# Letting VectorE add 22 more of the gathered experts into x in a two-layer mixer kernel

## The chip, the cores and the metric

The kernel runs on one core of a Trainium2 chip. The metric is the device time of one launch in microseconds. Before the change it takes 1716.57 us (median of three runs, 1715.81 to 1717.68). All arithmetic is float32.

## The reference, cut to what matters

Two layers work on 256 tokens of width 1024. Each layer mixes tokens (a convolution, a stick-breaking attention, a state-space scan), attends to 256 memory rows, and ends with a lookup of experts ("PEER"): for each token 8 heads choose 16 experts each out of 16384, and

```
u_e = jnp.take(u_tab, expert, axis=0)
v_e = jnp.take(v_tab, expert, axis=0)
act = jax.nn.gelu(jnp.einsum('chkd,cd->chk', u_e, xc))
return jnp.einsum('chk,chkd->cd', gate * act, v_e)   # added to x
```

So each token needs 128 rows of 8 KB (a row of u and a row of v side by side), a dot product with each u, and a sum of the v weighted with gate times gelu(dot).

## The kernel before, in words

Tokens lie on the 128 partitions, so there are two chunks of tokens and, with two layers, four stages (ci = 0 to 3; stage 0 is layer 0 with the first chunk). Each stage has 128 "experts", one for each head and rank. They are numbered n = 0 to 511 through all stages: n 0 to 127 belong to stage 0, 256 to 383 to stage 2. One expert n is one gather of 1 MB (a row of 8 KB for each of the 128 tokens).

The path of expert n:

- GpSimd (queue POOL) issues the gather into slot n % 9 (lines 1039 to 1058). Ahead of it, it waits until the expert that used the slot before, n - 9, has been added (line 1054). GpSimd issues in order of n.
- VectorE (DVE) forms the dot product (`dot_of`, line 1897: one instruction and a small read of the accumulator).
- After an odd n, ScalarE (ACT) takes the gelu of the pair (line 1438) and VectorE multiplies it with the gate (`coefficients`, line 1918).
- If TAKER[n] is "tensor", ScalarE builds a diagonal matrix of the coefficients (`diagonal`, line 1425; four buffers in turn), and TensorE (PE) multiplies it with the v half of the slot and sums into two banks of PSUM (`add_expert`, lines 922 to 935: four matmuls of 128x512). The last one frees the slot (slot_used).
- If TAKER[n] is "vector", no diagonal and no matmul exist; VectorE does x = slot * coefficient + x in one instruction of 128x1024 (`add_slot`, lines 1906 to 1914), and that frees the slot (slot_added).

Before the change 33 of the 512 experts are of the second kind: none of n 64 to 103 and none of n 320 to 367.

The order on every engine is written out ahead of time by ticks. Tick G0 + n (G0 = 100) is the turn of expert n's dot product. Each engine's program is one loop over ticks. On VectorE (lines 1958 to 1978) a tick is: the dot product of n, then the addition of n - 2 if VectorE takes it, then the pieces of other work that are due ("strands"), then, for odd n, the coefficients of n - 1 and n. On TensorE the strands come first and then the addition of n - 2. Engines run in this order and wait where their input isn't there.

The strands are what the next stage needs. While experts 0 to 127 of stage 0 pass, stage 1 runs its mixing, its memory attention and its queries; VectorE also prepares the constants of layer 1's scan (`setup`, lines 1504 to 1577), in ticks 71 onward of stage 1, and the top-k routing of each coming head (`routes`, lines 1795 to 1890). At the end of the memory attention VectorE adds its result to x (line 1793), ScalarE forms the root of the mean square of x (`root_of_x`, lines 1082 to 1086), VectorE its reciprocal (line 1606) and the normed rows `htok`, which TensorE then transposes (line 795). For layer 1's memory keys (98 ticks after stage 1 begins) ScalarE squares the memory rows (line 1355) and takes their root (line 1356), VectorE the reciprocal (line 1626), ScalarE scales the rows (line 1361), and TensorE transposes them (line 893).

The weights of these stages come in blocks of 1 MB on SyncE's queue into a ring of three buffers (and some others), and each load waits until TensorE has finished with the block before it (lines 998 to 1010). They share the 16 DMA engines with the gathers.

Of the kernel before, what the change touches and what calls it, by code (L numbers as in the profile page):

```python
# [71 lines left out]
PER = PH * TOP  # L72
NST = L * NC
NG = NST * PER
# [43 lines left out]
def turned_anew(ci, h):  # L118
# [2 lines left out]


TAKER = ["vector" if (n < 16 or 104 <= n < 144) and n % 8 in (2, 4, 7)
         or n < NG - PER and 44 <= n % PER < 60 and n % 4 == 2 else "tensor" for n in range(NG)]

TAKEN = [TAKER[:n].count(TAKER[n]) for n in range(NG)]

# [1938 lines left out]
```

How the kernel before makes its waits and increments, by code:

```python
            def fill(b, name):  # L412
                if contents[b]:
                    eng.wait_ge(emptied[b], contents[b])
                turn[name] = (b, contents[b])
                contents[b] += 1
# [1 line left out]
            def read_out(name):  # L418
                b, n = turn[name]
                eng.wait_ge(emptied[b], n + 1)
# [1 line left out]
            def take(ci, what):  # L422
                l, c = divmod(ci, NC)
                if c and (l, what) in stays:
                    j = stays[l, what]
                    return home(spots[j][0]), j
                p = place(ci, what)
                j = len(order)
                spots.append((p, sum(p == q for q, _ in spots)))
                order.append((l, what))
                if c == 0 and what >= FIRST["wq"] and (what - FIRST["wq"] in KEPT[l]
                                                       or what - FIRST["wq"] not in HEADS[ci]):
                    stays[l, what] = j
                eng.wait_ge(loaded[p], 16 * (spots[j][1] + 1))
                return home(p), j
# [21 lines left out]
            def warm():  # L457
                eng.wait_ge(warm_ready, 1)
                for _ in range(WARM):
                    mm(bank[0][:, :], cands[:, 0:P], cands[:, :], start=True, stop=True)
# [1 line left out]
            def mix_lins(ci):  # L463
# [4 lines left out]
                yield at + 3  # L468
                if ci == 0:
                    eng.wait_ge(const_ok, CONSTS)
                eng.wait_ge(norm_diag, 2 * ci + 1)
# [478 lines left out]
            def full(name):  # L950
                b, n = turn[name]
                eng.wait_ge(filled[b], n + 1)
```

## Time and profile before

| | |
|---|---|
| median of 3 runs | 1716.57 us |
| the profiled execution | 1715.26 us |
| its span | 1713.3 us |
| TensorE matmul busy | 1583.6 us, 92% |
| VectorE busy | 1214.1 us, 71% |
| moved from HBM | 672.81 MB, 393 GB/s over the span |

Times within the profile are microseconds from the start of the span. In a row of the view by windows, "(x50)" is the number of instructions that started in the stretch, PEclk the granted clock of TensorE (1.00 is 2.4 GHz, 0.50 is 1.2 GHz), DMA share how busy the 16 DMA engines were, and GB/s what they moved. In a row of the timeline, "[3.05 <-DMA ...]" says that the engine stood idle for 3.05 us and what ended it.

### The profile page before, as it was taken

The numbers are of one execution on the slowest core, as the hardware profiler recorded it, in microseconds if no ns is written. First come the engines' busy times: TensorE is split into PE (matmuls) and PEld (weight loads), VectorE is DVE, ScalarE is ACT, GpSimd is POOL, SyncE is SP. The second block draws the span as 40 slices with busy tenths as digits, with TensorE's granted clock in tenths as the row PEclk, the third lists the DMA queues.
The fourth block names the chain that finished last, engine by engine and source line by source line (L and its number), as shares of the span: only waits on it lengthen the run. The fifth ranks groups of instructions, "written<-read, shape, count | busy, mean of one in ns | idle before, by whom it ended". The sixth has DMA issues, their size and how long they took to land.

```text
span 1713.3 us, 19636 instructions
## 1 busy us (share of the span) xinstructions
PE 1583.6 (92%) x6618; PEld 964.4 (56%) x6618; DVE 1214.1 (71%) x3359; ACT 608.6 (36%) x1461; POOL 588.6 (34%) x527
## 2 busy tenths in 40 slices
PE   9999899999999999998998889999999999777786
PEld 8877776546557777644645447544656554232232
DVE  7820699985887767997565677996666777677765
ACT  4143432553435133255232242254433223222222
POOL 0000343442334323344333342343333544333341
PEclk9999999999999999999999999999999999999999
DMA  9644899999999999999999999999999999999996
GB/s 387 247 162 182 321 419 421 414 419 420 421 419 400 412 423 415 420 421 422 421 422 421 421 421 420 413 397 398 421 413 412 421 421 422 421 422 422 421 421 271
DMA packets 93860, 675.16 MB, mean 394 GB/s; under 512 B 10408, under 2 KB 10688, under 8 KB 12224
## 3 DMA queue, kind: packets, MB, share of 16 engines
q0 software_dynamic: 73728, 536.90, 75.7%
q1 hardware_dynamic: 20032, 137.00, 19.7%
q8 instruction: 53, 0.87, 0.2%
q14 instruction: 47, 0.39, 0.1%
HBM read 672.81 MB, written 1.05 MB: 393 GB/s over the span
## 4 chain that ended last, share of the span: by engine, by line
PE 56%; DMA 27%; DVE 10%; ACT 5%; issue 2%; POOL 0%; SPq 0%; DVEq 0%; POOLq 0%
DMA slots<-expert_rows,expert 26%; PE bank L930 25%; PE bank L445 12%; PE bank L623 5%; DVE slots L1897 4%; PE bank L918 3%; PE bank L915 3%; ACT diag L1425 1%; PE bank L490 1%; PE bank L508 1%; DVE sg L1464 1%; PE bank L453 1%; DMA slots<-w_blocks 1%; PE bank L711 1%; PE bank L690 1%
## 5 line engine op out<-in xcount | busy, mean ns | idle before, releaser
L930 PE MATMUL bank<-slots,diag 128*128 128x512 f32 x1916 | 905.3, 609 | 109.3 <-ACT diag L1425 106.2
L1055 POOL DMA_INDIRECT slots<-expert_rows,expert x512 | 586.7, 1146 | 1099.6 <-PE bank L930 863.1
L1897 DVE CUSTOM_DVE_ANT_0 slots<-slots,htok 128x1024 f32<-128x1024 f32 x512 | 625.2, 1222 | 256.8 <-DMA slots<-expert_rows,expert 255.3
L930 PEld LDWEIGHTS bank<-slots,diag 128*128 128x128 f32 x1916 | 348.9, 193 | 516.1 <-issue 325.1
L1438 ACT ACTIVATE gel<-dot 128x2 f32<-128x2 f32 (+1 forms) x258 | 52.4, 203 | 568.4 <-DVE dot L1897 567.6
L1425 ACT ACTIVATE diag<-ident,coef 128x128 f32<-128x128 f32 x479 | 168.4, 395 | 200.5 <-DVE coef L1464 192.9
L445 PEld LDWEIGHTS bank<-hT,ring 128*128 128x128 f32 x1552 | 187.3, 192 | 42.0 <-issue 39.6
L445 PE MATMUL bank<-hT,ring 128*128 128x128 f32 x1552 | 188.2, 275 | 1.8 <-DMA ring<-w_blocks 0.9
L1464 DVE SCALAR_TENSOR_TENSOR coef<-gel,ginv,gexp 128x2 f32<-128x2 f32 (+1 forms) x258 | 55.1, 213 | 102.6 <-ACT gel L1438 101.3
L1438 ACT ACT_TABLE_LOAD x68 | 87.2, 1283 | 1.2
L1464 DVE SCALAR_TENSOR_TENSOR sg<-pad,prm,sg 128x128 f32<-128x128 f32 x240 | 71.7, 344 | 0.0
L623 PE MATMUL bank<-ring,hT 128*128 128x512 f32 x104 | 48.2, 592 | 0.0
L623 PE MATMUL bank<-ring,products 128*128 128x512 f32 x96 | 45.1, 592 | 0.0
L1464 DVE SCALAR_TENSOR_TENSOR x<-slots,coef,x 128x1024 f32<-128x1024 f32 x33 | 42.3, 1281 | 0.0
L1897 DVE DVE_READ_ACCUMULATOR2_ANT dot<- 128x1 f32 x512 | 42.2, 82 | 0.0
L445 PE MATMUL bank<-hT,slots 128*128 128x128 f32 x288 | 33.9, 275 | 0.2 <-DMA slots<-w_blocks 0.2
L445 PEld LDWEIGHTS bank<-hT,slots 128*128 128x128 f32 x288 | 33.3, 192 | 0.5 <-issue 0.3
L445 PEld LDWEIGHTS bank<-hT,kept 128*128 128x128 f32 x256 | 30.5, 192 | 4.8 <-issue 4.8
L623 PEld LDWEIGHTS bank<-ring,hT 128*128 128x128 f32 x104 | 19.7, 191 | 23.9 <-issue 23.9
L1401 ACT ACT_TABLE_LOAD x25 | 32.1, 1283 | 0.4
L445 PE MATMUL bank<-hT,kept 128*128 128x128 f32 x256 | 30.8, 275 | 0.0
L490 PE MATMUL bank<-ring,hT 128*128 128x256 f32 x128 | 30.2, 380 | 0.0
(333 smaller groups left out, 1603.2 us busy)
## 6 DMA issues: line engine op xcount, KB each, us to landing
ring<-w_blocks SPq DMA_DIRECT2D x92, 1024.0 KB, 9.2
slots<-w_blocks SPq DMA_DIRECT2D x22, 1024.0 KB, 14.1
slots<-expert_rows,expert POOLq DMA_INDIRECT x512, 15.2
kept<-w_blocks SPq DMA_DIRECT2D x4, 1024.0 KB, 12.3
keys<-w_blocks SPq DMA_DIRECT2D x2, 1024.0 KB, 11.1
kv<-w_blocks SPq DMA_DIRECT2D x2, 1024.0 KB, 13.6
prm<-small SPq DMA_DIRECT2D x2, 768.0 KB, 13.3
x<-x_rows SPq DMA_DIRECT2D x2, 512.0 KB, 10.9
```

The lines of the kernel that those rows point to most:

```text
L445: last = mm(bank[b][:, a * P:(a + 1) * P], w[:, k, a * P:(a + 1) * P], src[:, k, :], start=k == 0, stop=k == KT - 1)
L490: last = mm(bank[b][:, 0:BW], hT[:, k, :], w[:, k, :], start=k == 0, stop=k == KT - 1)
L623: last = mm(bank[b + i][:, :], src[:, first + k, :], w[:, k, i * 512:(i + 1) * 512], start=start and k == 0, stop=stop and k == 1)
L915: last = mm(bank[b][:, a * M:(a + 1) * M], w[:, k, a * P:(a + 1) * P], memH[l][:, k, :], start=k == 0, stop=k == KT - 1)
L918: last = mm(bank[b][:, a * BW:(a + 1) * BW], memH[l][:, k, a * P:(a + 1) * P], w[:, k, :], start=k == 0, stop=k == KT - 1)
L930: last = mm(bank[h][:, :], diag[:, i % DIAGS, :], slots[:, n % SLOTS, D + h * 512:D + (h + 1) * 512], start=m == 0, stop=n == end)
L1055: nc.gpsimd.indirect_dma_start(slots[:, n % SLOTS, :], None, experts_d, bass.IndirectOffsetOnAxis(ap=idx[q % 2][:, k:k + 1], axis=0),).the ...
L1401: act(gexp[:, j, :], best[:, j, :], ACT.Exp, bias=nbest[:, j, :], accum_out=gsum[:, j, :])\
L1425: act(diag[:, i % DIAGS, :], ident[:, :], ACT.Copy, scale=coef[:, q % 2, k:k + 1])\
L1438: act(gel[:, q % 2, k:k + many], dot[:, q % 2, k:k + many], ACT.Gelu_apprx_tanh).then_inc(gelu_ready, 1)
L1464: return v.scalar_tensor_tensor(out=out, in0=in0, scalar=scalar, in1=in1, op0=op0, op1=op1)
L1897: v.tensor_tensor_reduce(out=slots[:, s, 0:D], in0=slots[:, s, 0:D], in1=htok[:, ph % 2, :], scale=1.0, scalar=0.0, op0=ALU.mult, op1=ALU.add,
```

## The change

The list that says who adds an expert gets one more clause. Of experts 64 to 103 and 320 to 367, those with n % 8 equal to 2 or 6 go from TensorE to VectorE.

```
 TAKER = ["vector" if (n < 16 or 104 <= n < 144) and n % 8 in (2, 4, 7)
-         or n < NG - PER and 44 <= n % PER < 60 and n % 4 == 2 else "tensor" for n in range(NG)]
+         or n < NG - PER and 44 <= n % PER < 60 and n % 4 == 2
+         or (64 <= n < 104 or 320 <= n < 368) and n % 8 in (2, 6) else "tensor" for n in range(NG)]
```

These are n = 66, 70, 74, 78, 82, 86, 90, 94, 98, 102 in stage 0, and 322, 326, 330, 334, 338, 342, 346, 350, 354, 358, 362, 366 in stage 2: 22 experts, all of even n. For each, four matmuls of 128x512 with their weight loads leave TensorE, one diagonal leaves ScalarE, and one instruction of 128x1024 is added on VectorE, in the tick of n + 2, right behind the dot product of n + 2. The wait of the gather n + 9 turns from slot_used to slot_added. Bytes moved, strands and ticks stay the same.

## Rows read from the trace of the kernel before

**Rows 1.** Windows: PE, PEld, DVE, ACT, POOL busy (x), PEclk, DMA share, GB/s.

```profile
380.00:440.00 60.00, 57.08 (x290) 38.90 (x291) 35.51 (x103) 25.02 (x63) 19.20 (x19) 1.00 1.01 421
440.00:490.00 50.00, 48.17 (x171) 26.14 (x170) 45.28 (x129) 16.85 (x40) 18.05 (x14) 1.00 1.01 421
490.00:530.00 40.00, 38.01 (x190) 25.32 (x190) 30.67 (x99) 24.56 (x50) 12.18 (x11) 0.96 1.01 414
530.00:535.00 5.00, 5.00 (x28) 3.50 (x27) 0.98 (x2) 2.92 (x8) 1.50 (x2) 1.00 0.82 303
...
640.00:740.00 100.00, 100.00 (x493) 67.02 (x493) 84.38 (x246) 31.44 (x71) 35.83 (x31) 1.00 1.01 418
```

**Rows 2.** Windows, as rows 1, of the stretch in which experts 320 to 367 pass.

```profile
1200.00:1255.00 55.00, 53.92 (x283) 37.70 (x282) 32.41 (x89) 20.88 (x56) 18.83 (x18) 1.00 1.01 421
1255.00:1280.00 25.00, 25.00 (x75) 12.28 (x74) 21.15 (x66) 11.92 (x26) 9.32 (x8) 1.00 1.00 409
...
1300.00:1320.00 20.00, 20.00 (x89) 12.18 (x88) 16.34 (x53) 8.85 (x20) 7.71 (x9) 1.00 1.00 401
```

**Rows 3.** Gathers: landing in 488 to 512, 512 to 536, 1540 to 1600; POOL's timeline.

```profile
DMA to landing us min/median/max: 10.2/12.5/14.4
...
DMA to landing us min/median/max: 8.0/10.4/12.1
...
DMA to landing us min/median/max: 15.1/16.1/17.1
...
531.43 0.94 POOL L1055 DMA_INDIRECT slots<-expert_rows,expert  x1 [3.94 <-PE bank L930]
```

**Rows 4.** Windows of line 1897 alone (two instructions for each expert): DVE busy (x).

```profile
180.00:442.60 262.60, 99.46 (x162) 0.98 1.00 413
442.60:490.40 47.80, 18.32 (x30) 1.00 1.01 421
```

**Rows 5.** Timeline of TensorE, 497 to 530 us.

```profile
497.25 5.40 PE L930 MATMUL bank<-slots,diag 128*128 128x512 f32 x8 [1.99 <-ACT diag L1425]
...
516.94 1.88 PE L930 MATMUL bank<-slots,diag 128*128 128x512 f32 x4
518.66 1.95 PE L445 MATMUL bank<-hT,kv 128*128 128x128 f32 x16
...
528.77 1.88 PE L930 MATMUL bank<-slots,diag 128*128 128x512 f32 x4
```

**Rows 6.** Timeline of ScalarE: the diagonals of 100 and 101.

```profile
515.49 0.69 ACT L1425 ACTIVATE diag<-ident,coef 128x128 f32<-128x128 f32 x2 [0.29 <-DVE coef L1464]
```

**Rows 7.** Timeline of VectorE, 442 to 537 us.

```profile
442.67 1.22 DVE L1897 CUSTOM_DVE_ANT_0 slots<-slots,htok 128x1024 f32<-128x1024 f32 x1 [3.05 <-DMA slots<-expert_rows,expert]
...
491.40 0.17 DVE L1606 RECIPROCAL rs<-root 128x1 f32<-128x1 f32 x1 [1.12 <-ACT root L1086]
...
496.54 0.22 DVE L1464 SCALAR_TENSOR_TENSOR coef<-gel,ginv,gexp 128x2 f32<-128x2 f32 x1 [3.28 <-ACT gel L1438]
...
520.32 0.17 DVE L1626 RECIPROCAL mrs<-mroot 128x2 f32<-128x2 f32 x1 [1.64 <-ACT mroot L1356]
...
534.02 0.22 DVE L1464 SCALAR_TENSOR_TENSOR coef<-gel,ginv,gexp 128x2 f32<-128x2 f32 x1 [5.42 <-ACT gel L1438]
...
535.30 1.28 DVE L1464 SCALAR_TENSOR_TENSOR x<-slots,coef,x 128x1024 f32<-128x1024 f32 x1
536.50 0.08 DVE L1825 MATCH_VALUE_LOAD cands<-tops,scores 128x8 f32 x1
```

**Rows 8.** Waits of VectorE: from 443 to 490 us, then from 1200 to 1340 us.

```profile
DVE slots L1897 <- DMA slots<-expert_rows,expert: 3.0, 1, 3.0
...
DVE coef L1464 <- ACT gel L1438: 21.2, 13, 4.0
```

**Rows 9.** Windows, as rows 1: TensorE's clock behind its wait.

```profile
495.00:500.00 5.00, 3.01 (x8) 1.18 (x6) 3.29 (x11) 3.15 (x6) 0.60 (x1) 0.81 1.02 419
500.00:505.00 5.00, 5.00 (x23) 3.22 (x22) 4.66 (x25) 0.90 (x3) 2.04 (x2) 0.85 1.01 419
```

## The prediction

> **What bounds the kernel now.** I read the busy times by windows first, since the share over the whole span mixes stages. The last two numbers of such a row are what matters: from 380 to 490 us the DMA engines move 421 GB/s at a share of 1.01 [rows 1], and in other busy stretches of the trace they never do better for long. So the rate at which 1 MB gathers and weight blocks arrive sets the pace, and the bytes don't change. In such a stretch neither TensorE's nor VectorE's work costs anything, as long as slots come free in time. The launch gets longer or shorter only by time in which the DMA engines starve. I therefore looked for windows below 421: 530 to 535 us with 303 GB/s [rows 1], 1255 to 1280 with 409 and 1300 to 1320 with 401 [rows 2]. A dip means that no slot was free early enough to issue the next gather.
>
> How much room there is before starving is seen in the time from a gather's issue to its landing. With a full queue, late in the kernel, it is 16.1 us; around 500 us 12.5, around 524 us 10.4, and it touches 8.0 [rows 3], where the rate breaks down. I take 8 us as the landing time of an empty queue, so what is above 8 is slack: some 4.5 us at 500, 2.4 at 524, none at 531.
>
> Then the places of the 22 experts. Two instructions of line 1897 are one expert: 162 by 442.6 us and 30 more by 490.4 [rows 4], so experts 0 to 80 have had their dot product by 442.6, and 81 to 95 follow until 490.4. Since an addition follows the dot product two experts later, those of 66 to 78 lie before 442.6, those of 82 to 90 in the second stretch, and those of 94 to 102 behind it. The clause's other half falls into the 140 us behind 1200 [rows 2]. Of the first half most lies where DMA is at 421: nothing can be gained there before 530 us, only lost.
>
> **What each addition trades.** Off TensorE go four matmuls: behind such a group of four the next piece starts after 518.66 - 516.94 = 1.72 us [rows 5]. That makes 22 x 1.72 = 38 us. A diagonal of about 0.35 us goes off ScalarE (two take 0.69) [rows 6]; ScalarE is not late where it counts, so this is priced at nothing. On VectorE comes one instruction of 1.28 us, behind which the next starts after 536.50 - 535.30 = 1.20 us [rows 7]. So 22 x 1.20 = 26.4 us for VectorE. Which of it counts is decided stretch by stretch.
>
> **Experts 66 to 78: nothing.** From 380 to 440 us VectorE is busy 35.5 of 60 us [rows 1], and its last wait there, of 3.05 us for a landing at 442.67, comes after the four additions [rows 7]. That idle time is the cover. The slots come free at about the same moment as before.
>
> **Experts 82, 86, 90: 3.6 us later on VectorE.** From 443 to 490 us VectorE waits once, for that landing, and then for nothing [rows 8]; 45.28 of 50 us are busy, the rest is the gap between instructions [rows 1]. It runs scan constants, top-k and dot products back to back. Three additions fall in before the coefficients of 92 and 93. The next things are a chain: coefficients, then on ScalarE diagonals, squares and root, then VectorE's reciprocal at 491.40 (it waited 1.12 us for that root), the table loads of ScalarE, a gelu, and the coefficients of 94 and 95 at 496.54, for which VectorE had waited 3.28 us [rows 7]. These waits can't absorb the delay, since their own releaser starts from VectorE. So the chain arrives 3 x 1.20 = 3.6 us late, at 500.1, and TensorE, which at 497.25 had waited 1.99 us for just these diagonals [rows 5], starts there at 500.9.
>
> **Experts 94 and 98: another 2.4 us.** Between 496.5 and 519 VectorE has no wait worth a name (the next one, 1.64 us at 520.32, is for a root that ScalarE forms behind the diagonals of 100 and 101 at 515.49, again started by VectorE) [rows 7, 6]. The coefficients of 100 and 101 come 3.6 + 2.4 = 6.0 us late, their diagonals at 521.5, and TensorE adds expert 100 at 521.9 instead of 516.94: 5.0 late [rows 5].
>
> **What TensorE gives back.** Between the additions of 100 and 103 TensorE ran without a gap, 528.77 - 516.94 = 11.8 us [rows 5]; without expert 102 it is 10.1. Expert 103 is added at 532.0 instead of 528.77: 3.2 us late, and so the gather of expert 112 (the 113th) that waits for its slot, at 531.43 [rows 3]. Expert 102's own addition adds 1.20 on VectorE, but ahead of 534.02 VectorE had 5.42 us idle [rows 7], which covers it. The slack at this point is none, and the ones ahead of it (2.4 us at the median [rows 3]) don't suffice for 5.0 either. From here to 740 us TensorE is busy 100% [rows 1], so it can't catch up, and DMA time lost is never regained: the first half costs 3.2 us. Bounds: 0 if the queue's slack is larger than I read it and holds the whole delay, and 6.0 if TensorE's saving doesn't help; I take 3.2, since the rate of 303 GB/s at 530 says that the queue is empty there.
>
> **The second half: a gain of 1.7 us.** From 1200 to 1340 TensorE is at its limit (25.00 of 25, 20.00 of 20), VectorE is not (32.41 of 55, 16.34 of 20) [rows 2], and VectorE's waits for a gelu alone are 21.2 us there [rows 8], 13 of them, against 12 x 1.20 = 14.4 added. TensorE loses 12 x 1.72 = 20.6 us of work and gets ahead, so slots come free earlier. What that can bring is only the starved time: 25 x (1 - 409/421) + 20 x (1 - 401/421) = 0.7 + 0.95 = 1.7 us. Bounds: 0 and about 2. I take 1.7, because by 1260 four experts, 6.9 us of TensorE, are saved already.
>
> **Sum.** The profiled execution of 1715.26 us becomes 1715.26 + 3.2 - 1.7 = 1716.8. The median of the runs lies 1.3 above that execution, so the forecast is 1716.57 + 1.5 = 1718.1 us. A measurement of this kernel tells about 0.2%, 3.4 us, from no change: this is no change, with a tilt to slower.
>
> **Rivals.**
> *TensorE's clock falls in its new waits (slower).* The wait of 1.99 us at 497 was followed by a granted clock of 0.81 and 0.85 in two windows of 5 us [rows 9]: (0.19 + 0.15) x 5 / 0.5 = 3.4 us at 1.2 GHz, that is 1.7 us of work lost. The change makes longer waits: TensorE has three experts less before 490 us while its diagonals come up to 3.6 us later, and again ahead of expert 100. A drop behind 521.9 has nothing to cover it and adds 1.7 us; two of them, or one twice as long, 3.4. Then 1719.8 to 1721.5. It decides from the first drop between 505 and 532 us. Against it: the new waits are several short ones, with matmuls between.
> By the Trainium skill (TensorE: Matmul & The Clock Gate, "HAM oscillation") bursts of matmuls with waits between them are throttled again each time and the next burst starts at half speed. The trace agrees in the one place shown [rows 9].
> *Only the gain comes (faster).* If the queue holds the delay before 530, or TensorE's freed 17 us (10 experts) make stage 1's chains start earlier, the first half costs 0 and the starved 5 x (1 - 303/421) = 1.4 us at 530 us goes too: 1716.57 - 1.7 - 1.4 = 1713.5, and with the 40 us before it at 414 (0.7 us) 1712.8. For it: TensorE is the fuller engine in the sum, 92% against 71% (the table ahead). Against: VectorE's one wait in 443 to 490 us [rows 8].
> *DMA hides it all.* Nothing starves more or less: 1716.6. For it: 421 GB/s in most windows. Against: three dips that depend on slots.
>
> **Chances.** Forecast 45%, clock 25%, only the gain 17%, all hidden 13%. Beyond +3.4 us (1720.0) fall an eighth of the forecast's share, whose cost may go up to its bound of 6.0, and four fifths of the clock's: 0.06 + 0.20 = 0.26 slower. Beyond -3.4 us (1713.1) lies over half of the gain's share, with a little for gains not seen: 0.12 faster. The rest, 0.62, is no change. The range of 1713.0 to 1721.8 leaves about a tenth out at either side.
>
> **What would show it.** Right: the coefficients of 94 and 95 near 500.1 us; the 113th gather near 534.7 instead of 531.43; below 421 GB/s for longer around 520 to 540; 421 from 1255 to 1320; VectorE's dot products after 740 us all 3 us later than now, and after 1340 only 1.5. Wrong: VectorE with idle time inside 445 to 490 and the 113th gather at 531 or earlier, or a stretch beyond 1200 in which VectorE's chain holds the slots.

## The result: 0.17% slower, a time in the forecast's range for partly other reasons

After the change the kernel takes 1719.28 us (median of 20 runs, 1717.3 to 1722.93), beside 1716.21 us before (20 runs, 1714.97 to 1717.68): a ratio of 1.0017 with a 95% interval of [1.0011, 1.0023], so 3.1 us slower, between 1.9 and 3.9. That is under the 0.2% which the prediction called no change; with this many runs it can still be told from zero. The profiled execution takes 1717.66 us (span 1715.6), 2.4 more than that of before.

From the page of the profile after: the busy times, the chain that ended last, and two groups (out<-in, count, busy, mean ns, idle ahead and what ended it).

```profile
PE 1552.8 (91%) x6530; PEld 946.5 (55%) x6530; DVE 1240.3 (72%) x3381; ACT 601.6 (35%) x1439; POOL 587.2 (34%) x527
...
PE 44%; DMA 34%; DVE 14%; ACT 5%; issue 3%; POOL 0%; SPq 0%; DVEq 0%; POOLq 0%
...
L931 PE MATMUL bank<-slots,diag 128*128 128x512 f32 x1828 | 870.2, 611 | 137.0 <-ACT diag L1426 133.0
...
L1465 DVE SCALAR_TENSOR_TENSOR x<-slots,coef,x 128x1024 f32<-128x1024 f32 x55 | 70.3, 1279 | 0.0
```

The work moved as the diff says. TensorE has 88 matmuls less (22 x 4) and is busy 30.8 us less; VectorE has 22 additions more and is busy 26.2 us more. The span has not fallen with TensorE's work. The same lines of the page of before show where TensorE's share of the chain went:

```profile
PE 56%; DMA 27%; DVE 10%; ACT 5%; issue 2%; POOL 0%; SPq 0%; DVEq 0%; POOLq 0%
...
L930 PE MATMUL bank<-slots,diag 128*128 128x512 f32 x1916 | 905.3, 609 | 109.3 <-ACT diag L1425 106.2
```

TensorE's part of the chain fell from 56% to 44%, DMA's rose from 27% to 34% and VectorE's from 10% to 14%. TensorE's waits for a diagonal grew from 106.2 to 133.0 us. So most of the freed time became waiting.

The windows of after that answer to [rows 1, 2, 9], columns as there:

```profile
440.00:490.00 50.00, 42.94 (x138) 22.18 (x137) 47.85 (x133) 13.59 (x31) 16.08 (x14) 0.90 1.00 409
485.00:490.00 5.00, 5.00 (x29) 3.52 (x28) 4.90 (x8) 0.48 (x2) 3.09 (x3) 1.00 0.86 308
490.00:530.00 40.00, 32.15 (x162) 21.68 (x161) 32.35 (x94) 23.02 (x41) 10.97 (x12) 0.91 0.98 394
495.00:500.00 5.00, 1.54 (x10) 1.14 (x10) 1.44 (x4) 4.67 (x8) 0.94 (x1) 0.99 1.01 420
500.00:505.00 5.00, 5.00 (x20) 2.91 (x19) 4.69 (x16) 0.82 (x3) 1.88 (x2) 0.67 1.03 415
...
520.00:525.00 5.00, 4.22 (x13) 2.43 (x14) 3.36 (x8) 4.65 (x10) 0.48 (x1) 0.66 1.01 428
530.00:535.00 5.00, 5.00 (x36) 4.04 (x36) 4.16 (x13) 3.46 (x12) 1.53 (x1) 1.00 0.97 388
535.00:540.00 5.00, 5.00 (x25) 3.09 (x24) 2.27 (x4) 2.30 (x5) 2.70 (x2) 1.00 0.74 275
...
1255.00:1280.00 25.00, 22.13 (x66) 10.46 (x64) 21.01 (x61) 10.43 (x21) 9.03 (x9) 1.00 1.01 421
1300.00:1320.00 20.00, 17.34 (x88) 11.38 (x87) 16.66 (x47) 7.08 (x17) 10.72 (x9) 1.00 1.02 420
```

In the first half the rates are lower than before (409 for 421, 394 for 414), and the breakdown that stood at 530 to 535 with 303 GB/s now stands at 535 to 540 with 275. In the second half the two dips are gone: 421 for 409, 420 for 401. Both look as the prediction drew them. A further dip, of 308 GB/s from 485 to 490 us, was not foreseen.

The chain of the first half, in the timelines of after. VectorE:

```profile
493.86 0.17 DVE L1607 RECIPROCAL rs<-root 128x1 f32<-128x1 f32 x1 [1.12 <-ACT root L1087]
...
498.99 0.22 DVE L1465 SCALAR_TENSOR_TENSOR coef<-gel,ginv,gexp 128x2 f32<-128x2 f32 x1 [3.52 <-ACT gel L1439]
...
520.07 0.22 DVE L1465 SCALAR_TENSOR_TENSOR coef<-gel,ginv,gexp 128x2 f32<-128x2 f32 x1
```

TensorE: two waits ahead of 490 us, then the additions of experts 95, 100 and 103:

```profile
446.09 3.78 PE L931 MATMUL bank<-slots,diag 128*128 128x512 f32 x4 [3.24 <-ACT diag L1426]
...
475.14 2.95 PE L931 MATMUL bank<-slots,diag 128*128 128x512 f32 x4 [3.81 <-ACT diag L1426]
...
499.70 3.62 PE L931 MATMUL bank<-slots,diag 128*128 128x512 f32 x4 [3.46 <-ACT diag L1426]
...
520.78 3.47 PE L931 MATMUL bank<-slots,diag 128*128 128x512 f32 x4 [3.34 <-ACT diag L1426]
...
532.48 1.88 PE L931 MATMUL bank<-slots,diag 128*128 128x512 f32 x4
```

POOL, the gather of expert 112:

```profile
535.13 0.94 POOL L1056 DMA_INDIRECT slots<-expert_rows,expert  x1 [3.60 <-PE bank L931]
```

Three readings. First, the gather of expert 112 (the 113th) is issued at 535.13 instead of 531.43 [rows 3]. The traces differ from that of before by up to 1.4 us ahead of anything the change touches: the gather of expert 48 stands at 325.27 here and at 325.94 before. So against its own start it is 3.70 + 0.67 = 4.4 us late. Below, "late" is always counted so, against the gather of expert 48. Second, four matmuls that took 1.88 us at 516.94 before [rows 5] take 3.47 at 520.78, behind a wait of 3.34, in a window with a granted clock of 0.66: part of the time TensorE stood at its lower level of 1.2 GHz. Third, this is not the first such place: behind the waits of 3.24 and 3.81 us at 446 and 475 us four matmuls take 3.78 and 2.95 us, and the granted clock from 440 to 490 us is 0.90 where it was 1.00.

Two things were then open: why the first half's loss came so near to the forecast although a clock drop was not in the sum, and whether the second half's gain, which the windows show, is in the time at all.

### The profile page after: what moved, and what is told of

Same layout as the page of the kernel before. It is cut to its first block, busy times and chain, and to the rows that moved or that the text cites. A ratio compares the mean times of both kernels' runs of the same rounds, so it can differ in the third digit from the quotient of the medians.

```text
span 1715.6 us, 19482 instructions
## 1 busy us (share of the span) xinstructions
PE 1552.8 (91%) x6530; PEld 946.5 (55%) x6530; DVE 1240.3 (72%) x3381; ACT 601.6 (35%) x1439; POOL 587.2 (34%) x527
## 4 chain that ended last, share of the span: by engine, by line
PE 44%; DMA 34%; DVE 14%; ACT 5%; issue 3%; POOL 0%; SPq 0%; DVEq 0%; POOLq 0%
DMA slots<-expert_rows,expert 33%; PE bank L931 17%; PE bank L446 10%; DVE slots L1898 6%; PE bank L624 4%; PE bank L919 3%; PE bank L916 3%; DVE x L1465 1%; ACT diag L1426 1%; PE bank L491 1%; PE bank L509 1%; ACT L1439 1%; DMA slots<-w_blocks 1%; DVE sg L1465 1%; PE bank L524 1%
## 5 line engine op out<-in xcount | busy, mean ns | idle before, releaser
L931 PE MATMUL bank<-slots,diag 128*128 128x512 f32 x1828 | 870.2, 611 | 137.0 <-ACT diag L1426 133.0
L931 PEld LDWEIGHTS bank<-slots,diag 128*128 128x128 f32 x1828 | 331.0, 193 | 531.3 <-issue 301.5
L1426 ACT ACTIVATE diag<-ident,coef 128x128 f32<-128x128 f32 x457 | 161.8, 395 | 193.5 <-DVE coef L1465 192.4
L1465 DVE SCALAR_TENSOR_TENSOR x<-slots,coef,x 128x1024 f32<-128x1024 f32 x55 | 70.3, 1279 | 0.0
L624 PEld LDWEIGHTS bank<-ring,products 128*128 128x128 f32 x96 | 19.2, 204 | 23.6 <-issue 23.6
L446 PE MATMUL bank<-hT,kept 128*128 128x128 f32 x256 | 30.8, 275 | 0.0
```

The lines of the kernel that those rows point to most:

```text
L446: last = mm(bank[b][:, a * P:(a + 1) * P], w[:, k, a * P:(a + 1) * P], src[:, k, :], start=k == 0, stop=k == KT - 1)
L624: last = mm(bank[b + i][:, :], src[:, first + k, :], w[:, k, i * 512:(i + 1) * 512], start=start and k == 0, stop=stop and k == 1)
L931: last = mm(bank[h][:, :], diag[:, i % DIAGS, :], slots[:, n % SLOTS, D + h * 512:D + (h + 1) * 512], start=m == 0, stop=n == end)
L1426: act(diag[:, i % DIAGS, :], ident[:, :], ACT.Copy, scale=coef[:, q % 2, k:k + 1])\
L1465: return v.scalar_tensor_tensor(out=out, in0=in0, scalar=scalar, in1=in1, op0=op0, op1=op1)
```

## Experiments

Three sets of runs, each with runs of the kernel before beside it. Every edit is to the list TAKER, unless shown otherwise; `...` in these diffs stands for the clauses that were there before.

### Each half alone

```
first_half:    + or 64 <= n < 104 and n % 8 in (2, 6)
second_half:   + or 320 <= n < 368 and n % 8 in (2, 6)
```

> Only the ten experts of 64 to 103 go to VectorE. Theory A (the whole loss is made in the first half, and the second half gives nothing back, since the starved time around 1255 to 1320 us isn't on the path of the DMA engine that finishes last): +2.5 to +3.5 us, the same as the whole change. Theory B, as forecast (the mean rate counts, the second half gives back 1.7 us): +4 to +5 us.

> Only the twelve experts of 320 to 367 go to VectorE. Theory A: 421 GB/s from 1255 to 1320 us and still the same time, within 0.7 us. Theory B: 1.7 us faster. Both expect the dips at 1255 to 1280 (409 GB/s before) and 1300 to 1320 (401) to be gone.

Measured: first half alone 1719.13 us for 1715.39, ratio 1.0023 [1.0014, 1.0032]; second half alone 1715.51 for 1715.39, ratio 1.0000 [0.9991, 1.0009]. All of the loss is in the first half, and the second gains nothing that can be measured. The first half alone does not tell the two theories apart: its +3.7 us lies between their ranges, in an interval of 2.4 to 5.5. The second half does, though narrowly, since its interval reaches from -1.5 to +1.5 us and the forecast was -1.7. Yet its dips are closed. The windows of the second half alone:

```profile
1255.00:1280.00 25.00, 21.98 (x67) 10.68 (x66) 19.49 (x56) 10.50 (x22) 9.51 (x8) 1.00 1.01 420
1300.00:1320.00 20.00, 17.27 (x90) 11.65 (x89) 17.79 (x52) 6.44 (x16) 9.02 (x7) 1.00 1.01 420
...
1695.00:1700.00 5.00, 4.15 (x10) 2.00 (x11) 2.91 (x6) 1.57 (x6) 0.00 (x0) 1.00 0.12 49
1700.00:1705.00 5.00, 4.74 (x11) 1.63 (x10) 2.91 (x7) 1.24 (x5) 0.00 (x0) 1.00 0.04 15
```

The end of the kernel before, by windows, for comparison:

```profile
1695.00:1700.00 5.00, 4.27 (x10) 2.01 (x11) 2.96 (x7) 1.50 (x5) 0.00 (x0) 1.00 0.32 131
1700.00:1705.00 5.00, 4.74 (x11) 1.62 (x9) 2.98 (x7) 1.21 (x4) 0.00 (x0) 1.00 0.04 15
```

Most bytes did come earlier: from 1695 to 1700 us 49 GB/s are left instead of 131. But in the next window both have 15 GB/s at a share of 0.04, which is less than one engine of sixteen (0.06). The packets of the trace show that one engine: in before the last 15 packets of 8 KB run one at a time from 1698.28 to 1702.90 us, each as the one ahead of it ends, and with the second half alone the last 22 do so from 1696.23 to 1703.01. The others were done 2 us earlier, this one was not. And the last dot product waits for its landing until the same time. VectorE's timeline, of the second half alone and then of before:

```profile
1703.49 1.23 DVE L1898 CUSTOM_DVE_ANT_0 slots<-slots,htok 128x1024 f32<-128x1024 f32 x1 [0.74 <-DMA slots<-expert_rows,expert]
```

```profile
1703.38 1.22 DVE L1897 CUSTOM_DVE_ANT_0 slots<-slots,htok 128x1024 f32<-128x1024 f32 x1 [0.74 <-DMA slots<-expert_rows,expert]
```

VectorE's waits from 1200 to 1340 us (waited for: us in total, times, longest) say the same. Before, and then with the second half alone:

```profile
DVE coef L1464 <- ACT gel L1438: 21.2, 13, 4.0
DVE slots L1897 <- DMA slots<-expert_rows,expert: 13.4, 13, 2.6
```

```profile
DVE slots L1898 <- DMA slots<-expert_rows,expert: 33.1, 26, 3.4
DVE coef L1465 <- ACT gel L1439: 3.5, 8, 1.6
```

The waits for a gelu went from 21.2 to 3.5 us, and those for a landing came in their place, from 13.4 to 33.1 us: the stretch became bound by landings, and their end did not move.

How a gather lands can be counted in the trace, since each is reported in 16 parts. Worked out from these landing events: by how much the first 15 parts of a gather are ahead of its last one (mean over the 15 and over the gathers named), and the time from the last part of the gather of 320 to the last part of the last gather, 511.

```
us                           lead, 340-360  lead, 370-390  lead, 390-410  last part of 320 to last part of 511
before                            2.9            2.7            3.2            508.5
first half alone                  3.3            2.5            3.2            507.9
second half alone                 5.6            5.5            6.2            508.2
the whole change                  5.0            5.1            5.9            508.4
whole, without 82, 86, 90         3.2            3.6            4.4            508.2
```

With the second half in, the 15 other parts land two to three us earlier beside the last one (0.3 to 1.2 in the last row, which is hardly outside the 1.8 to 3.7 us that all kernels without the second half show), and the last part of the last gather does not: 508.2 to 508.4 us beside 508.5 before, and 508.2 to 508.5 in the seven further executions without the second half whose records are whole. A gather counts as landed only when the last of the 16 is there. By the Trainium skill (DMA: Bandwidth & Descriptors, "Why a DMA increments its semaphore by 16 and not by 1") a DMA runs on up to 16 engines that finish independently, and only the full 16 means that all data has landed. The trace agrees: there is a part that comes 2.9 us behind the mean of the others where the dips are (gathers 340 to 360 land from 1258 to 1319 us), and 6.5 behind it in the gathers of 490 to 511 of before. So a dip of the mean rate was time of the fifteen, not of the one that sets the pace. That the last part is that of the same engine all through is inferred; the packets show it at the very end alone, and what makes it late is left open.

That the whole change lost 3.1 us and the first half alone 3.7 and 4.4 is no gain of the second half either: by the gather of 320, ahead of any gain there, the whole change is 2.9 us behind before and the first half 4.6 in both runs (landing events, counted from the gather of 40).

### Which part of the first half costs

```
three_early:   + or n in (82, 86, 90)
only_102:      + or n in (102,)
late_three:    + or n in (94, 98, 102)
without_three: the whole change, and n not in (82, 86, 90)
```

> Only experts 82, 86 and 90 go to VectorE. Theory A (VectorE has no idle time between 443 and 515 us, and its chain of coefficients, root, gelu is what TensorE waits for at 497): coefficients of 94 and 95 3.6 us late, gather 112 3 to 3.6 us late, +2.5 to +3.6 us in all, since no addition of TensorE goes after 500 us. Rival C (the additions 94 and 98 with their waits do the harm): near 0.

> Only expert 102 goes to VectorE, whose addition lies ahead of VectorE's idle 5.42 us at 534, while TensorE has no gap from 497 to 740 us. Theory A: TensorE gets 1.72 us ahead at gather 112, the dip at 530 us gets smaller, and the time falls by 0.5 to 1.7 us. If only the mean rate falls there and the last DMA engine isn't starved: 0.

> Only experts 94, 98 and 102 go to VectorE. Theory A: VectorE is 2.4 us late at the coefficients of 100 and 101, TensorE adds expert 100 1.4 us late and 103 0.3 us early, so the sum is within 0.7 us of before, and the three early and the three late ones together (1.3 and 0) cost less than the first half's 3.7, since each alone fits nearly into 1.1 us of slack. Rival (the costs add): 2.4 us.

> The whole change without experts 82, 86 and 90, so 19 experts go to VectorE. Theory A (a delay of gather 112 below about 1 us is held by the slack of the DMA engine that finishes last, and the second half neither costs nor gives): within 0.7 us of the kernel before. Rival (each addition on VectorE costs some): +2.5 us, 19/22 of the whole change's 2.9.

Measured: 82, 86 and 90 alone 1716.62 for 1715.39, ratio 1.0009 [1.0000, 1.0018]; 102 alone 1.0004 [0.9995, 1.0013]; 94, 98 and 102 alone 1.0000 [0.9991, 1.0009]; the whole change without 82, 86 and 90 1714.92 for 1715.16, ratio 1.0001 [0.9991, 1.0010]. The last one is the plainest: give three of the 22 back to TensorE and the loss is gone. But the three alone cost only 1.2 us, less than was expected, and the late three alone nothing. The loss is no sum of prices per expert: the three alone cost 1.2, and the seven others of the first half, which the last kernel has, -0.2, but all ten 3.7 and 4.4. It is the same with TensorE's wait ahead of expert 100, which is 0.44 us with the three, 1.88 with the others and 3.36 with all ten. The reading is that the loss grows from the point where the delays, put together, exceed what is spare. POOL's timeline of 82, 86 and 90 alone, then of the whole change without them:

```profile
532.82 0.94 POOL L1056 DMA_INDIRECT slots<-expert_rows,expert  x1 [3.40 <-PE bank L931]
```

```profile
529.89 1.04 POOL L1056 DMA_INDIRECT slots<-expert_rows,expert  x1 [2.13 <-PE bank L931]
```

The first is 2.3 us late, the second 0.6 early. With 102 alone the same gather is 2.1 us early, and the window of 530 to 535 us is better than before (375 GB/s for 303):

```profile
530.00:535.00 5.00, 5.00 (x31) 3.67 (x30) 4.38 (x11) 1.33 (x4) 3.30 (x3) 1.00 0.95 375
```

One theory expected 0.5 to 1.7 us less from that. None is measured, and the interval of -0.9 to +2.2 us excludes all of that range above 0.9. It fits the second half's finding.

The late three alone hold a second finding. TensorE's timeline:

```profile
516.82 3.11 PE L931 MATMUL bank<-slots,diag 128*128 128x512 f32 x4 [3.35 <-ACT diag L1426]
```

Here too a long wait ahead of expert 100 ends in a slow start, and the kernel loses nothing: its gather of 112 is only 0.8 us late. So a fall of the clock need not cost time by itself; the reading is that it does where the delay has used up what is spare.

### Was it VectorE's full stretch?

Eight instructions of 0.35 us are taken off VectorE at about 475 us (the second step of layer 1's phase constants is left out, so these phases are less exact), once with the first half of the change and once with the kernel before.

```
-                    yield stt(phase[:, t, :], times[:, :], ulo[:, t:t + 1], phase[:, t, :], ALU.mult, ALU.add)
+                    yield (stt(phase[:, t, :], times[:, :], ulo[:, t:t + 1], phase[:, t, :], ALU.mult, ALU.add)
+                           if l == 0 else None)
```

> The first half alone (ten experts), and eight of VectorE's instructions of 128x129 for layer 1's scan constants (the last correction of the phase, 0.35 us each, around 475 to 479 us) are left out, so layer 1's scan is computed from less exact phases. Theory A (VectorE without idle time from 443 to 515 us makes the delay): gather 112 comes about 2.9 us earlier than with the first half alone, and of the 3.7 us lost 2.5 to 3 come back, so +0.7 to +1.5 us. Rival (another cause, as GpSimd's issues next to VectorE's additions): still +3 to +4.

> The kernel before with the same eight instructions left out. Theory A (before the change the DMA engine that finishes last had some 1 us of slack there, so an earlier VectorE wins nothing): within 0.7 us of before. Forecast's reading (the dip at 530 us is on the path): 1.4 us faster.

Measured: first half relieved 1716.63 us for 1715.15, ratio 1.0008 [0.9999, 1.0017]; before relieved 1.0001 [0.9992, 1.0010]. So with 2.8 us less for VectorE some 2.2 of the first half's 3.7 us are gone (the intervals, -0.2 to 2.9 and 2.4 to 5.5, just overlap), while the kernel before gains nothing from the same relief: VectorE's time in this stretch is priced only once the 10 additions are in it. The gather of 112 is 1.7 us late instead of 5.0. That is 3.3 less: from each run's own start TensorE begins expert 100 some 1.9 us earlier than in the first half alone, and its four matmuls take 1.4 us less, because the wait no longer ends in a slow start. So this run takes off delay and a clock drop together. TensorE's timeline of the first half relieved:

```profile
519.57 1.98 PE L931 MATMUL bank<-slots,diag 128*128 128x512 f32 x4 [3.35 <-ACT diag L1426]
```

The wait is 3.35 us, as long as in the first half alone (3.36), and yet these four take 1.98 us and not 3.37. So the length of this one wait does not decide alone whether the clock falls. What else does is left open.

### TensorE kept busy in its wait

To take the clock apart from the delay, TensorE multiplies the identity by itself into a free bank while it waits for expert 100's diagonal, with the first half of the change. The bank is overwritten afterwards.

```
+                if n == 100:
+                    eng.wait_ge(emptied[4], contents[4])
+                    for _ in range(24):       # 13 in kept_short
+                        mm(bank[4][:, 0:P], ident[:, :], ident[:, :], start=True, stop=True)
```

> The first half alone, with 24 small matmuls of the identity into a bank that is free, in TensorE's wait of 3.3 us ahead of expert 100's addition (about 2.7 us of work). Theory D (the clock drop behind that wait, which stretched the four matmuls from 1.88 to 3.47 us, is part of the loss): no drop at 520 us, gather 112 1.6 us earlier, 1 to 1.6 us faster than the first half alone, so +2.1 to +2.7. If the clock had no part: +3.7.

Measured: 1718.57 us for 1715.15, ratio 1.0019 [1.0010, 1.0028]. Inconclusive: the fillers took 5.52 us and ran past the wait, so the clock stayed at 1.00 but the additions started late. They were cut to 13, and the first half was run again on the same chip.

> The first half alone with 13 matmuls of the identity (26 rows of 0.11 us, 2.9 us) in TensorE's wait of 3.3 us ahead of expert 100's addition, instead of the 24 that took 5.5 us and ran past it. Theory D (the clock drop behind the wait is part of the loss): clock 1.00 from 520 to 525 us, gather 112 some 1.5 us earlier than in the first half alone, and 0.8 to 1.6 us faster than it. If the clock had no part in the loss: the same as the first half alone.

> The first half alone, a second time, beside the run with the 13 small matmuls on the same chip: +3 to +4.5 us against the kernel before.

Measured: with 13 fillers 1717.06 us for 1715.16, ratio 1.0012 [1.0003, 1.0021]; the first half again 1719.57, ratio 1.0023 [1.0013, 1.0032]. TensorE's timeline with the 13 fillers, then of the first half again:

```profile
518.86 3.07 PE L949 MATMUL bank<-ident 128*128 128x128 f32 x26
522.38 1.98 PE L931 MATMUL bank<-slots,diag 128*128 128x512 f32 x4 [0.45 <-ACT diag L1430]
```

```profile
522.05 3.78 PE L931 MATMUL bank<-slots,diag 128*128 128x512 f32 x4 [3.34 <-ACT diag L1426]
```

And the windows of 520 to 525 us, in the same order:

```profile
520.00:525.00 5.00, 4.55 (x30) 3.40 (x29) 4.79 (x14) 4.65 (x11) 0.63 (x2) 1.00 1.02 426
```

```profile
520.00:525.00 5.00, 2.95 (x4) 1.40 (x5) 4.52 (x14) 4.65 (x10) 0.00 (x0) 0.59 1.01 428
```

With the gap filled the clock is 1.00 instead of 0.59 and the four matmuls take 1.98 instead of 3.78 us, 1.8 less, though they start 0.33 later. Without the fillers the lower clock also reaches into the next 5 us (0.72 from 525 to 530), and in the landing events the filled run is 2.2 us ahead by the gather of 118 and 2.3 by that of 511. The medians differ by 2.5 us. The two intervals against before overlap, but the 11 and the 10 times themselves, taken on one chip, give 0.8 to 3.3 us for the difference (95%, by resampling). So the clock has a part in the loss, and its size is known only so far. What is left of the first half then, 1.9 us, is not taken apart further: VectorE's delay is in it, and so are the slow starts ahead of this one (the filled run has a clock of 0.66 from 500 to 505 us). By the Trainium skill (TensorE: Matmul & The Clock Gate, "HAM oscillation") bursts with waits between them are throttled again and the next one starts at half speed. The trace agrees in its rows of 3.11, 3.47 and 3.78 us; the first half relieved, with its 3.35 us of wait and 1.98 of matmul, shows that not every such wait is followed by it.

## How late the gather is, and what it costs

All runs side by side, sorted by cost. "Late" is the issue of the gather of 112 against before (531.43), less the same difference of the gather of 48 (325.94). The next three columns are from the landing events: the time from the last part of the gather of 40 to that of 100, of 118 and of 511. All four are of one profiled execution. The cost is the difference of the medians.

| kernel | 112 | 48 | late | 40 to 100 | 40 to 118 | 40 to 511 | cost |
|---|---|---|---|---|---|---|---|
| first half again | 537.70 | 326.22 | 6.0 | 190.0 | 250.7 | 1393.8 | 4.4 |
| first half | 535.85 | 325.38 | 5.0 | 190.0 | 249.6 | 1393.4 | 3.7 |
| kept busy, 24 | 536.03 | 324.58 | 6.0 | | | | 3.4 |
| the whole change | 535.13 | 325.27 | 4.4 | 189.4 | 250.0 | 1392.3 | 3.1 |
| kept busy, 13 | 535.25 | 325.82 | 3.9 | 189.9 | 248.5 | 1391.5 | 1.9 |
| first half, relieved | 532.45 | 325.23 | 1.7 | 189.4 | 246.7 | 1390.3 | 1.5 |
| 82, 86, 90 | 532.82 | 325.04 | 2.3 | 189.4 | 246.7 | 1390.2 | 1.2 |
| before, relieved | 526.67 | 325.06 | -3.9 | 189.0 | 244.6 | 1388.5 | 0.3 |
| 102 | 527.99 | 324.64 | -2.1 | 189.8 | 245.4 | 1390.4 | 0.2 |
| second half | 529.72 | 325.49 | -1.3 | 189.5 | 245.0 | 1389.6 | 0.1 |
| before | 531.43 | 325.94 | 0 | 189.4 | 244.8 | 1389.4 | 0 |
| 94, 98, 102 | 531.36 | 325.08 | 0.8 | 189.7 | 245.5 | 1389.5 | -0.1 |
| all without 82, 86, 90 | 529.89 | 325.04 | -0.6 | 189.4 | 245.4 | 1389.7 | -0.2 |

(With 24 fillers some landing records are missing.) "Late" scatters by itself: the second half alone changes nothing ahead of 740 us and stands at -1.3. Within that the table says three things. Up to the gather of 100 the last part lands at the same time in every kernel (189.0 to 190.0), though its issue is 1.3 us late with the whole change and 1.9 and 1.7 with the first half, so the queue holds that much in full. The dip at 485 us cost nothing either, then. By the gather of 118 the first half is 4.8 us behind before, the whole change 5.2. At 511 the loss is 4.0 and 2.9, so 0.8 and 2.3 us were won back on the way. A late gather costs its delay less mostly 1 to 2 us, and an early one gives nothing that was measured.

## Why the prediction came out as it did, point by point

The forecast was 1718.1 us and no change; 1719.28 came, 0.17% above before and inside the range. In differences it was +1.5 against a measured +3.1, and +1.5 lies under the interval of 1.9 to 3.9. The step that failed is the gain of the second half. In the first half the clock and the slack were both mis-sized, in opposite directions.

- **The bound.** Right in kind: DMA sets the pace, and the freed 38 us of TensorE bought nothing. Wrong in measure: the mean rate was read as the path.
- **66 to 78 at nothing.** No run tested them alone. The whole change without 82, 86 and 90 has them and costs nothing, which fits. It also has TensorE's wait at 446 us, 3.27 long, so that one comes from these four and is free.
- **82, 86, 90 late by 3.6 us on VectorE.** Right. From 443 to 495 us VectorE of after waits once, 1.1 us for the root, and the coefficients of 94 and 95 come at 498.99. Before they came at 496.54 [rows 7]; 2.45 and the 0.67 of the start make 3.1, where 3.6 was said. What the sum did not see is TensorE's wait at 475 us with the slow start behind it. It belongs to these three: alone they give one of 4.80 us there, and the kernel without them has none. It lies ahead of the gather of 100, whose last part is not late.
- **Expert 100 at 521.9, 5.0 late.** Measured 520.78: 3.84 + 0.67 = 4.5 late, and 5.2 in the first half alone. Right.
- **Gather 112 late by 3.2 us.** Measured 4.4, and 5.0 and 6.0 with the first half alone. Expert 100 came 0.5 less late than said, and the part missing is the clock drop, 3.47 - 1.88 = 1.6 us in the whole change, which the sum left to a rival: 3.2 - 0.5 + 1.6 = 4.3.
- **Slack at that gather: none, and lost time never regained.** Too strict, by 1 to 2 us: 3.9 us of delay cost 1.9, 0.8 cost nothing, and of the 5.2 us that the whole change had lost by the gather of 118 it had 2.9 left at 511. Taking 8 us of landing time as an empty queue rested on one minimum [rows 3] beside a median of 10.4. The landing events of before fit a small slack that shrinks to this place: the last part of gathers 100, 112 and 113 lands 3.4, 2.6 and 1.2 us behind the mean of the others.
- **The first half: +3.2.** Measured +3.7 and +4.4 alone. Near by luck: a missing clock drop (about 2 us) and a missing slack (1 to 2 us) cancel in part.
- **The second half: -1.7.** The step that failed. It turned 409 and 401 GB/s into time by 1 - 409/421 and 1 - 401/421. The windows rose to 421 and 420 as said, and the time did not move: 1.0000 [0.9991, 1.0009], and the last dot product at 1703.49 for 1703.38. Nor is a gain by that rule seen with expert 102 alone (+0.2) and with the kernel before relieved (+0.3, its gather 3.9 us early), though these two intervals, down to -0.9 and -1.4 us, do not exclude it. Put at 0 it takes the forecast from +1.5 to +3.2, beside the +3.1 that came; that this is so close is the luck of the first half.
- **The rivals.** The clock rival came true in its mechanism: a drop between 505 and 532 us with nothing to cover it. Its total was 1719.8 to 1721.5, and what came is just under it. The drop at 500 us cost no more than before: granted clocks of 0.99 and 0.67 lose as much as 0.81 and 0.85 [rows 9]. Those at 446 and 475 us came unforeseen and ahead of where it looked. "Only the gain" fell with the first half, and with the second. "DMA hides it all" holds for the second half alone.

Of the signs foretold, those for the coefficients, the gather of 112, the rates around 520 to 540 and 421 GB/s from 1255 on are there. The one that asked for 3 us behind 740 and only 1.5 behind 1340 is not: from the gather of 320 on the whole change takes as long as before (508.4 and 508.5 us), and its last dot product, in VectorE's timeline, starts 2.36 us after that of before at 1703.38, as much as the two profiled executions differ (2.40), and 3.0 after it counted from the gather of 48:

```profile
1705.74 1.23 DVE L1898 CUSTOM_DVE_ANT_0 slots<-slots,htok 128x1024 f32<-128x1024 f32 x1 [0.74 <-DMA slots<-expert_rows,expert]
```

No version here beats the kernel before. The best ones (without 82, 86 and 90; the late three; the second half) equal it.

## What to carry to other kernels

A dip of the mean DMA rate is not yet time on the path: a transfer has landed when its last part has, so look at what the waiting engine waits for after the dip, and at the last window of the launch, where the share under one engine tells who finished last. Work can be moved for nothing where both engines wait, but check each place for the chain that runs through the engine which receives it: here the whole loss went when three additions of 22 were taken out of the 47 us (443 to 490) in which VectorE had no wait. And a new wait of a few us ahead of a burst of matmuls is to be priced with the slow start that may follow, not as the wait alone; where the delay stays within what is spare, neither costs.

## What the runs showed that was not expected

- The last of the 16 parts of a gather lands 6.5 us behind the mean of the others (gathers 490 to 511, before), while the mean rate is 422 GB/s at a share of 1.01 (1630 to 1690 us). When slots came free earlier, the fifteen got 2 to 3 us further ahead and the last one did not.
- A slow start behind a wait makes four matmuls of 1.88 us take 2.95 to 3.78. Ahead of expert 100, waits of 3.34 to 3.36 us were followed by it four times (the whole change, both runs of the first half, and 94, 98 and 102 alone) and one of 3.35 us was not. At 446 us one of 3.24 was (the whole change) and one of 3.27 was not (without 82, 86 and 90: 1.98 us).
- 13 matmuls of the identity (26 of 128x128 in the trace, 3.07 us) in a wait are enough to keep the granted clock at 1.00 in the window that had 0.59 without them.
